# Two-branch trunk on eight cores: order of state steps, masks, scores and norm products in the output stage, and order of table loads and stores in the second layer

## The edit

Three orders are changed; no operation is added or removed. On TensorE the norm product of unit g-2 stands in front of the scores of unit g+1. On VectorE the two state steps of a unit stand around the masks, and the scaling comes last. On the sync engine's queue two of the four loads of `Bt` are issued ahead of the first store of `GTp`, and the other two behind the first and the second store.

```diff
@@ pe_out
             if g < NU // 2:
                 pe_st(l, 1, 2 * g)
+            if g >= 2:
+                norm(g - 2)
             if g + 1 < NU:
                 scores(g + 1)
-            if g >= 2:
-                norm(g - 2)
             if g < NU // 2:
                 pe_st(l, 1, 2 * g + 1)
             sums(g)
@@ dve_out
         for g in range(NU):
+            if g < NU // 2:
+                dve_st(l, 1, 2 * g)
             if g + 1 < NU:
                 masks(g + 1)
             if g < NU // 2:
-                dve_st(l, 1, 2 * g)
+                dve_st(l, 1, 2 * g + 1)
             if g >= 2:
                 scaled(g - 2)
-            if g < NU // 2:
-                dve_st(l, 1, 2 * g + 1)
             if tab is not None:
                 step(tab, pieces[g])
@@ prog_sp
             if l == 1:
-                for jq in range(4):
+                for jq in range(2):
                     sp_bt_in(1, jq)
             sp_chain_in(l)
             for b in range(NG[l], 8):
                 if (l, b) != (0, 0):
                     sp_gt_out(l, b)
+                if l == 1 and b - NG[l] < 2:
+                    sp_bt_in(1, b - NG[l] + 2)
                 if b > NG[l]:
                     sp_k_out(l, b - 1)
```

## The computation

```python
def trunk_layer(x, cond, p, s5_re0, s5_im0, gla0):
    mod = jax.nn.silu(cond) @ p['w_mod'] + p['b_mod']
    shift, scale, gate = jnp.split(mod[:, None, :], 3, axis=-1)
    h = rmsnorm(x, p['norm_g']) * (1.0 + scale) + shift
    proj = h @ p['w_in']
    u_a, gate_a, q, k, v, gate_b, g_low, m_a, m_b = jnp.split(proj, _split_points(), axis=-1)
    y_a, s5_re, s5_im = s5_branch(u_a, p, s5_re0, s5_im0)
    y_a = y_a * jax.nn.silu(gate_a)
    y_b, gla_s = gla_branch(q, k, v, g_low, p, gla0)
    y_b = y_b * jax.nn.silu(gate_b)
    merged = jax.nn.sigmoid(m_a) * (y_a @ p['w_pa']) + jax.nn.sigmoid(m_b) * (y_b @ p['w_pb'])
    x = x + gate * (merged @ p['w_o'])
    return x, s5_re, s5_im, gla_s

# inside gla_chunked, for both directions
    scores = jnp.einsum('bnihd,bnijhd,bnjhd->bnhij', q, decay, k)
    o_intra = jnp.einsum('bnhij,bnjhe->bnihe', scores, v)
    def step(s, inp):
        a_c, u_c = inp
        return a_c[..., None] * s + u_c, s
    o_inter = jnp.einsum('bnihd,bnhde->bnihe', q * jnp.exp(b), s_start)
# inside gla_branch
    o = rmsnorm(o, p['gla_norm_g'].reshape(GLA_HEADS, GLA_DV)).reshape(bsz, length, GLA_WIDTH)
```

## The kernel as it stood

| | before |
|---|---|
| time, median of 3 runs | 1388.07 us (1386.92 to 1388.27) |
| profiled execution: time / span of its slowest core | 1387.54 us / 1386.5 us |
| spans of the eight cores | 1371.8 to 1386.5 us |
| PE busy | 1079.4 us (78%) |
| DVE busy | 949.3 us (68%) |
| ACT busy | 652.5 us (47%) |
| chain that ended last | PE 45%, DVE 28%, ACT 10%, DMA 8%, issue 7% |

### Its profile

The page is one execution under the profiler, slowest core; times in us unless marked ns, Lnnn a source line. Parts: engine busy times, 40 slices in busy tenths (PEclk is TensorE's granted clock), DMA queues, the critical chain, the costliest instruction groups (busy, mean ns, idle before and its releaser), DMA issues.

```text
span 1386.5 us, 21167 instructions; the slowest of 8 cores (1371.8 to 1386.5 us)
## 1 busy us (share of the span) xinstructions
PE 1079.4 (78%) x7552; PEld 596.2 (43%) x7648; DVE 949.3 (68%) x1446; ACT 652.5 (47%) x1130; POOL 120.0 (9%) x175
## 2 busy tenths in 40 slices
PE   0327789949778655899999688997988666999995
PEld 0216654424444432444444376444455443444442
DVE  5899699945336668889587554995557776245455
ACT  2355563644538654233226637365477673222232
POOL 2810000010120003000100100000000000000000
PEclk9868899979979655999999799998999768999997
DMA  9997729751991112356994974934102312269114
GB/s 169 197 138 162 164 86 148 95 101 33 105 143 32 36 56 38 69 83 95 198 173 122 171 194 108 137 49 119 20 10 45 62 43 54 31 138 189 16 72 171
DMA packets 181398, 141.09 MB, mean 102 GB/s; under 512 B 53744, under 2 KB 154672, under 8 KB 180272
## 3 DMA queue, kind: packets, MB, share of 16 engines
q1 hardware_dynamic: 94736, 98.74, 30.1%
q0 software_dynamic: 86560, 41.00, 26.3%
HBM read 136.96 MB, written 43.75 MB: 130 GB/s over the span
## 4 chain that ended last, share of the span: by engine, by line
PE 45%; DVE 28%; ACT 10%; DMA 8%; issue 7%; SPq 0%; another core or an unknown queue 0%; DVEq 0%; ACTq 0%; POOL 0%; POOLq 0%
PE ps L1951 9%; PE ps L2029 7%; PE ps L1953 6%; PE ps L1378 4%; PE ps L1515 3%; DMA mb<-w_mod 3%; DVE T L1300 2%; PE ps L1456 2%; DVE T L1302 2%; PE ps L1156 2%; PE ps L1522 2%; DMA wbf<-w_o 2%; DMA tb_gt<-GTp 1%; DVE E L1331 1%; PE ps L846 1%
## 5 line engine op out<-in xcount | busy, mean ns | idle before, releaser
L1951 PE MATMUL ps<-hT,wbf 128*128 128x512 bf16 x748 | 179.7, 379 | 8.6 <-DVE mg L1992 3.4
L1973 ACT ACTIVATE sg<-ps 128x512 f32<-128x512 f32 x96 | 57.3, 597 | 178.0 <-PE ps L1953 172.4
L2029 PE MATMUL ps<-mg,wbf 128*128 128x512 bf16 x502 | 114.7, 387 | 5.5 <-DMA wbf<-w_o 2.7
L1951 PEld LDWEIGHTS ps<-hT,wbf 128*128 128x128 bf16 x768 | 73.5, 98 | 96.6 <-issue 12.3
L1378 PE MATMUL ps<-hT,wbf 128*128 128x512 bf16 x500 | 110.6, 379 | 0.8 <-issue 0.3
L535 POOL DMA_DIRECT2D wbf<-w_in x42 | 37.1, 885 | 771.5 <-PE ps L1953 241.6
L1998 DVE TENSOR_TENSOR tAb<-sg,ps 128x512 f32<-128x512 f32 x64 | 43.9, 687 | 57.4 <-ACT sg L1973 56.6
L1209 PE MATMUL ps<-wbf,hT 128*128 128x256 bf16 x512 | 66.7, 295 | 20.7 <-DVE hT L864 11.0
L2029 PEld LDWEIGHTS ps<-mg,wbf 128*128 128x128 bf16 x512 | 50.8, 99 | 68.4 <-issue 10.4
L2067 DVE SCALAR_TENSOR_TENSOR xo<-ps,gate_l,xo 128x512 f32<-128x512 f32 x64 | 47.0, 747 | 42.0 <-PE ps L2029 41.8
L1378 PEld LDWEIGHTS ps<-hT,wbf 128*128 128x128 bf16 x512 | 49.6, 98 | 60.1 <-issue 1.0
(11 more groups left out here) (272 smaller groups left out, 2173.2 us busy)
## 6 DMA issues: line engine op xcount, KB each, us to landing
wbf<-w_in POOLq DMA_DIRECT2D x32, 512.0 KB, 13.3
xt<-x SPq DMA_DIRECT2D x4, 2048.0 KB, 44.8
tb_bt<-stg SPq DMA_DIRECT2D x32, 256.0 KB, 4.2
Bt<-tb_bt SPq DMA_DIRECT2D x8, 1024.0 KB, 10.4
GT<-tb_gt SPq DMA_DIRECT2D x16, 512.0 KB, 8.1
mb<-w_mod POOLq DMA_DIRECT2D x16, 512.0 KB, 13.2
xo<-x SPq DMA_DIRECT2D x4, 2048.0 KB, 20.1
xs_scr<-xo SPq DMA_DIRECT2D x4, 2048.0 KB, 13.2
```

Source lines behind the costliest of these rows:

```text
L1951: pe.i.matmul(b1[:], wm[:, kt, oc2 * 128:(oc2 + 1) * 128], hTs(kt, tt * 512, 512), start=(kt == 0), stop=(kt == 7))
L1973: s_ma.inc(act.i.activation(SG[q % 2][:], PS[(q % 2) * 2][:], AF.Sigmoid), l, part, b, oc2, tt)
L2029: mm = pe.i.matmul(PS[q % 6][:], wv[oc // 2][:, kt, (oc % 2) * 128:(oc % 2 + 1) * 128], mg[:, kt * T + tt * 512: kt * T + (tt + 1) * 512], ...
```

## Forecast, written ahead of the run

The output stage was taken as bound by a closed loop of waits around VectorE's state steps. Minus 9 us there and 5.5 us from the queue make minus 14.5, taken as 13: 1375 us, range 1367 to 1384.

## On the chip

New time over old: 0.9839, so faster.

| | before | changed |
|---|---|---|
| time, median of 4 runs | 1388.17 us | 1364.82 us (1364.33 to 1367.48) |
| ratio | | 0.9839, 95% interval 0.9822 to 0.9856 |
| profiled execution: time / span of its slowest core | 1387.54 / 1386.5 us | 1367.48 / 1366.4 us |
| spans of the eight cores | 1371.8 to 1386.5 us | 1354.5 to 1366.4 us |
| PE busy | 1079.4 us (78%) | 1094.3 us (80%) |

The kernel became 22.3 us faster by the ratio. VectorE's work is the same to 1 us (part of the rise of PE busy is only the 96 matmul records that the trace of before lacks), so the gain is idle time taken out.

The account below looks back on a forecast made before the run.

Parts of the forecast that it names:

- The size of a unit with state steps: Output stage, first half: a unit falls from 5.07 us to 4.2 to 4.4 us, with VectorE's own work 3.91 us.
- The number of units: Output stage: about 0.75 us gained for six units, 4.5 us per layer and 9 us for both.
- The loop: Output stage: waits run through state step, its matmuls, scores 0.54, norm product 0.56, root activations, scaling, next state step.
- The seams: Ends of the stages: some gain is lost there, so minus 13 us is taken of the summed minus 14.5.
- The second half of the stage: Output stage without state steps: VectorE has masks and scaling only, so no difference is expected.
- The queue: Second layer: first GTp store behind two loads instead of four lands near 808, removing 4.8 us idle; about 5.5 us in all.
- The slow groups behind the wait: Second layer, TensorE's groups after the GTp wait, 1.75 and 3.40 us: about 1 us of slow clock saved.
- The way to the other side: Output stage: norm product waits for ScalarE's square, delaying scores and masks 0.5 us in 28 units; 1391 us; slower 0.04.

## Review

### Why the prediction named the right places and took little more than half of the gain

The forecast was 13 us less, at most 21; measured were 22.3 us less. The main cause of the gain is the new order on VectorE in the output stage. Alone it shortens that stage from 87.8 to 79.2 us in the first layer and from 72.0 to 63.6 us in the second, 16.9 of the 17.0 us of what the full change does there. In time it gave 11 us alone (ratio 0.9921), and the new order of the queue 5.8 us alone (0.9958). With both and TensorE's old order the ratio was 0.983 (two executions), against 0.9839 for the full change, so these two orders are the whole gain; that they gave 22 us together and 17 us apart, on different chips, isn't explained.

1. **The size of a unit with state steps: the term that was mis-sized.** The prediction read from VectorE's timeline that a unit takes 5.07 us, of which 1.16 us is idle, leaving 3.91 us of its own work. It then expected 4.2 to 4.4 us, a margin for which it had no row. Measured were 3.72 to 4.00 us, mostly 3.72 and 3.96 in turn. The 3.72 us is the engine's own work and nothing else; in the longer ones of the traced timeline it waits 0.23 or 0.24 us for a copy that ScalarE makes ([0.24 <-ACT Sx L1726]). So the 3.91 us still held about 0.2 us of short gaps. In all eight units together the masks' starts span 30.34 us instead of 40.03.

2. **The number of units.** The prediction counted six per layer, those that have both state steps and scaling. The first two have no scaling, but VectorE waited for scores and step matmuls in them as well. The start-to-start times of the masks fell from 5.43 and 4.81 us there to 3.29 and 3.95 us, 3.0 us together; the other six fell by 6.7 us. So the forecast's 4.5 us per layer was 9.7 us, less what point 4 takes. This is the other part of the term that was too small.

3. **The loop was named wrongly in part.** The prediction closed it through scores, norm product, root and scaling, and took both new orders as needed to open it. With the new order on TensorE alone the kernel got slower (ratio 1.0040, interval 1.0019 to 1.0060), because the scores then stand behind a norm product and VectorE waits 1.7 us for them instead of 1.16. With VectorE's order new, the old order on TensorE made no difference (stages 79.1 and 63.7 us against 79.0 and 63.7). What the trace of before held was simpler. The last thing VectorE did before its 1.16 us of idle time was a state step, and the scores it waited for stood behind the matmul that waited for just this step (kernel before, core 4; VectorE, then TensorE, then ScalarE and VectorE again):

```profile
1104.94 0.60 DVE L1702 SCALAR_TENSOR_TENSOR Tst<-Tst,EBL,ps 128x128 f32<-128x128 f32 x2
...
1105.69 0.42 PE L1676 MATMUL ps<-VT,KET 128*64 128x128 bf16 x4 [0.18 <-DVE Tst L1702]
1106.05 0.61 PE L1759 MATMUL ps<-QE,KE 64*128 64x128 bf16 x8
1106.59 0.61 PE L1768 MATMUL ps<-osq,onesH 128*128 128x512 bf16 x1
...
1107.95 0.63 ACT L1821 ACTIVATE ors<-orl 128x512 f32<-128x512 f32 x1
...
1107.90 0.60 DVE L1702 SCALAR_TENSOR_TENSOR Tst<-Tst,EBF,ps 128x128 f32<-128x128 f32 x2
1108.61 0.75 DVE L1859 SCALAR_TENSOR_TENSOR ors<-ps,vecs,ors 128x512 f32<-128x512 f32 x1
```

The forecast's loop is there too, and as long to 0.1 us: the root ends at 1108.58 and scaling starts at 1108.61, while VectorE had been free since 1108.50. But both loops go through state step, its matmul and scores, and the other one closes through masks, state step and scaling. So an earlier norm product alone can't open them. A second state step that no longer waits behind the scaling, and a first one that no longer waits behind the masks, do. The Trainium skill, "TensorE: Matmul & The Clock Gate", section "Architectural detail: the array is 16× 32×32, not 1× 128×128", says that ScalarE's and VectorE's queues are strict FIFO. A trace agrees: with the first step put back behind the masks, VectorE sat idle from 1102.98 to 1103.72 us before the second step ([0.74 <-PE ps L1676]), though ScalarE had finished at 1101.98 us the root for the scaling that stood behind it in the program.

4. **The seams.** The prediction took off 1.5 us for losses at the ends of the stages. One such loss was found: the first state step now stands ahead of the second masks and waits for a load of the initial state. VectorE idled 1.67 us there in the changed kernel, and the first two masks are 4.01 us apart instead of 2.08. That is 1.9 us in the second layer's stage; in the first layer's they are 3.24 us apart instead of 2.07, which is 1.2 us. Over the cores the loss is 1.2 to 3.6 us in the second layer and 1.0 to 2.2 us in the first. The second half of the stage, without state steps, took 28.7 us against 29.2, close to the forecast of no difference. In the second layer the account is then 9.7 − 1.9 + 0.5 = 8.3 us, against 8.2 measured as the median over the cores.

5. **The queue: right in mechanism, close in size partly by luck.** Forecast were 5.5 us from a store stuck behind four loads of 1 MB. The new queue order alone gave 5.8 us. The first store landed after 4.8 to 11.8 us instead of 15.9 to 20.4, and the wait of TensorE for the table was gone on all cores. The landing was forecast near 10 us after the issue. The slow groups behind the wait were taken at about 1 us; they cost 2.2 us (1.75 instead of 0.98 us, and 3.40 instead of 1.97). So the four cores that waited got 5.6 to 7.9 us shorter at the start of the second layer. The time fell less, as the other four gained at most about 1 us there and any of them can then be the slowest; with the queue order alone the mean of the eight cores' spans fell by 2.2 us only. These two errors cancel; that the gain falls on some cores only was no part of the forecast. The Trainium skill, "DMA: Bandwidth & Descriptors", section "Queues, rings and completion order", says that each DMA engine consumes the descriptors of one ring in order; the trace agrees, as the store's landing fell with the loads in front of it.

6. **The way to the other side** was that the norm product in front of the scores delays the masks by 0.5 us in every unit. That is real, 0.4 us per unit with TensorE's order alone, but only while VectorE waits for the scores. In the changed kernel the scores of the units with state steps are done before VectorE comes to its masks, mostly by 0.1 to 0.3 us only, and the delay lands in this slack. The sum of that rival doesn't come out either: 0.5 us for 28 units is 14 us, which against the 13 us of gain gives 1389 us and not 1391.

Why both steps had to move was shown by moving one back. The two steps of a unit and the steps of neighbouring units depend on each other through TensorE (0.42 us of matmul) and ScalarE (two to four copies). So VectorE's order should have something long between any two of them. State step, masks (1.28 us), state step, scaling (1.4 us) does. With the first step back behind the masks the two stand side by side, VectorE waits 0.74 us for the matmul and 0.7 to 0.8 us for the scores, and the stages are 90.4 and 74.3 us. That is longer than in the kernel before (87.8 and 72.0 us) and as long as with TensorE's order alone (90.6 and 74.8 us), which cost 2.8 us a stage; the same VectorE order with TensorE's old order was not run. With the second step back behind the scaling VectorE waits 0.82 us, and the stages are 83.7 and 68.7 us.

### What to carry to other kernels

When an engine's idle time per round is known and the program has enough independent work of that engine to put into the wait, expect the round to fall nearly to the engine's own busy time (here from 5.07 us to 3.72 to 4.00, with 3.72 of work), and take margins off only for a wait that a row shows. Put long independent work between every two links of a recurrence that passes through another engine: half of such a reordering may give almost nothing (here 0.2 and 0.5 us for one half alone, 4.7 and 5.0 us for the same half once the other was in place). Small stores that free a buffer go ahead of large loads that are needed later, and where the metric is the slowest of several cores, look at each core before adding up single gains.

### What the runs showed of the hardware beyond that

- The wait for the table was on some cores only. With the old queue order TensorE waited 3.7 to 4.9 us on four of eight cores in two kernels and on two of eight in a third, and 1.1 us or less on the others. With the new order it waited on none of 40 cores in five kernels. In the kernel before a landing time of 15.9 to 16.8 us cost 0.6 to 1.1 us, and one of 19.1 to 20.4 us cost 4.0 to 4.9 us. The landing time is not fixed by the queue order alone: it was 6.3 to 14.6 us in three other kernels with the new order, and 9.4 to 19.4 us in two others with the old one.
- Such a wait costs more than its length. With 3.8 to 4.9 us of waiting the stage was 5 to 7 us longer than on the cores of the same kernel that didn't wait so long: behind the wait the same 8 small matmuls took 1.75 us instead of 0.98, and the next 16 took 3.40 us instead of 1.97. The granted clock shows it. In the kernel before, the first row below is core 4 right behind its wait of 4.80 us, the second core 6 in the same work behind a wait of 0.62 us; the column PEclk is 0.54 in one, mostly the lower level of 1.2 GHz, and 1.00 in the other, the level of 2.4 GHz:

```profile
core 4: us, PE busy (x) PEld busy (x) DVE busy (x) ACT busy (x) POOL busy (x), PEclk, DMA share, GB/s
824.90:830.00 5.10, 5.08 (x25) 3.42 (x26) 4.99 (x5) 1.00 (x2) 0.00 (x0) 0.54 0.35 115
...
core 6: us, PE busy (x) PEld busy (x) DVE busy (x) ACT busy (x) POOL busy (x), PEclk, DMA share, GB/s
816.00:820.00 4.00, 4.00 (x35) 3.23 (x36) 3.93 (x4) 1.74 (x4) 0.00 (x0) 1.00 0.44 146
```
